# Weights kept as split parts in DRAM, or split anew in every group of tokens

### What does this kernel compute?

```python
p = rms_norm(x, norm_g) @ w_in                    # 1024 -> 5376 columns
aq, ak, av, ag, bq, bfg, bi, bg, ma, mb = split_projection(p)
...                                               # window attention (a), gated recurrence (b)
ya = (attn_o * silu(ag)) @ w_ba
yb = (rn * silu(bg)) @ w_bb
merged = sigmoid(ma) * ya + sigmoid(mb) * yb
y = rms_norm(x + merged @ w_o, final_norm_g)
```

### What does the change do?

Only the units of the first three blocks (six units) are stored in group 0 and loaded as parts later. All other plain, branch and output units are loaded raw in every group and split anew by ScalarE and VectorE, at the same steps of a group at which group 0 does it. Counts of splits (`split_no`) and the list of units whose split TensorE waits for (`MADE`) follow.

```diff
-MADE = {(g, *name) for g in range(GROUPS) for name in NAMES if g == 0 or name[0] in OP}
-KEEP = [name for name in NAMES if name[0] not in OP]
+KEEP = [name for name in NAMES if name[0] not in OP and name[0] < FIRST]
+AGAIN = [name for name in NAMES if name not in KEEP]
+MADE = {(g, *name) for g in range(GROUPS) for name in (AGAIN if g else NAMES)}
...
-    return n + 1 if g == 0 else UNITS + (g - 1) * NO + n - 2 * NP + 1
+    return n + 1 if g == 0 else UNITS + (g - 1) * len(AGAIN) + AGAIN.index(NAMES[n]) + 1
...
-            if g:
+            if (name, i) in KEEP and g:
                 sp.dma_start(w_unit[h][:].bitcast(F32), parts[PART[name, i]]).then_inc(w_landed[h], 16)
             else:
                 sp.dma_start(w_raw[h][:], w[name, :, 4 * i:4 * i + 4, :]).then_inc(w_landed[h], 16)
...
-        def high(b):
+        def high(b, g=0):
 
             for i in range(2):
-                u = 0, b, i
+                u = g, b, i
...
-                if g == 0 and FIRST <= b < NB and (b < NP or BLOCK[n] >= NP):
-                    high(b)
-                    keep_to(PART[b, 0] - 2)
+                if FIRST <= b < NB and (b < NP or BLOCK[n] >= NP):
+                    high(b, g)
+                    if g == 0:
+                        keep_to(PART[b, 0] - 2)
...
                 elif kind == "fetch":
+                    high(BLOCK[f"wab{a}"], g)
                     if g == 0:
-                        high(BLOCK[f"wab{a}"])
                         keep_to(PART[BLOCK[f"wab{a}"], 0] - 2)
```

### What does the profiler show before the change?

The page is one execution under the profiler, slowest core; times in us unless marked ns, Lnnn a source line. Parts: engine busy times, 40 slices in busy tenths (PEclk is TensorE's granted clock), DMA queues, the critical chain, the costliest instruction groups (busy, mean ns, idle before and its releaser), DMA issues.

```text
span 1544.6 us, 24749 instructions
## 1 busy us (share of the span) xinstructions
PE 1507.8 (98%) x9727; PEld 1455.9 (94%) x9727; DVE 1064.9 (69%) x1821; ACT 603.0 (39%) x1291; POOL 40.0 (3%) x24
## 2 busy tenths in 40 slices
PE   6999999999999999999999999999999999999996
PEld 5999889999999999999999999999999999999996
DVE  5577779887777655676878766654567687975624
ACT  5345653444226413464234420531345424441022
POOL 2000001000001000000100000100000010000000
PEclk9999999999999999999999999999999999999998
DMA  4743334322666653222212274545322221225452
GB/s 160 263 168 140 136 137 157 140 82 82 232 244 246 245 184 127 96 83 90 109 59 83 83 257 137 201 154 184 136 86 83 105 95 58 83 82 177 137 198 75
DMA packets 86035, 216.07 MB, mean 140 GB/s; under 512 B 10528, under 2 KB 27680, under 8 KB 85920
## 3 DMA queue, kind: packets, MB, share of 16 engines
q1 hardware_dynamic: 67920, 165.98, 31.4%
q10 hardware_dynamic: 18000, 48.51, 8.2%
HBM read 157.31 MB, written 57.15 MB: 139 GB/s over the span
## 4 chain that ended last, share of the span: by engine, by line
PE 86%; DVE 9%; ACT 3%; issue 1%; DMA 0%; ACTq 0%; DVEq 0%
PE bank L1391 26%; PE bank L1393 25%; PE bank L1392 25%; PE bank L1596 2%; PE bank L1522 1%; PE bank L1592 1%; PE bank L1540 1%; PE bank L1554 1%; PE bank L1564 1%; PE bank L1578 1%; DVE w_unit L1049 1%; DVE rs L1236 1%; PE bank L1531 1%; DVE x_acc L993 1%; DVE x_raw L1006 1%
## 5 line engine op out<-in xcount | busy, mean ns | idle before, releaser
L1391 PE MATMUL bank<-x_hi,w_unit 128*128 128x320 f32 (+2 forms) x1680 | 552.6, 329 | 8.3 <-ACT raw L807 3.5
L1393 PE MATMUL bank<-x_hi,w_unit 128*128 128x320 f32 (+2 forms) x1680 | 542.4, 323 | 0.0
L1392 PE MATMUL bank<-x_lo,w_unit 128*128 128x320 f32 (+2 forms) x1680 | 541.9, 323 | 0.0
L1391 PEld LDWEIGHTS bank<-x_hi,w_unit 128*128 128x128 f32 x1680 | 316.4, 188 | 18.3 <-issue 7.0
L1392 PEld LDWEIGHTS bank<-x_lo,w_unit 128*128 128x128 f32 x1680 | 316.6, 188 | 0.4
L1393 PEld LDWEIGHTS bank<-x_hi,w_unit 128*128 128x128 f32 x1680 | 316.3, 188 | 0.0
L1391 PE MATMUL bank<-m_hi,w_unit 128*128 128x384 f32 (+1 forms) x384 | 125.8, 328 | 1.1 <-DVE w_unit L1049 1.1
L1393 PE MATMUL bank<-m_hi,w_unit 128*128 128x384 f32 (+1 forms) x384 | 123.8, 322 | 0.0
L1392 PE MATMUL bank<-m_lo,w_unit 128*128 128x384 f32 (+1 forms) x384 | 123.8, 322 | 0.0
L1049 DVE TENSOR_TENSOR w_unit<-w_raw,w_unit 128x512 fp32r<-128x512 f32 x124 | 84.4, 687 | 30.9 <-ACT w_unit L704 20.1
L1049 DVE TENSOR_TENSOR w_unit<-raw,w_unit 128x512 fp32r<-128x512 f32 x105 | 71.4, 689 | 23.4 <-ACT w_unit L704 23.0
(11 more groups left out here) (214 smaller groups left out, 2531.1 us busy)
## 6 DMA issues: line engine op xcount, KB each, us to landing
w_unit<-w_parts SPq DMA_DIRECT2D x176, 512.0 KB, 4.0
w_parts<-w_unit ACTq DMA_DIRECT2D x88, 512.0 KB, 3.8
w_raw<-in_w SPq DMA_DIRECT2D x88, 256.0 KB, 3.3
raw<-in_w SPq DMA_DIRECT2D x84, 256.0 KB, 4.0
res<-in_x_t SPq DMA_DIRECT2D x12, 704.0 KB, 6.8
x_raw<-in_x_t SPq DMA_DIRECT2D x12, 384.0 KB, 7.6
out_y<-res SPq DMA_DIRECT2D x12, 384.0 KB, 6.2
x_raw<-in_x_t SPq DMA_DIRECT2D x12, 320.0 KB, 6.0
```

Source lines behind the costliest of these rows:

```text
L1391: pe.matmul(out, w_h, m_h, start=first, stop=False, **more)
L1392: pe.matmul(out, w_h, m_l, start=False, stop=False, **more)
L1393: return pe.matmul(out, w_l, m_h, start=False, stop=last_of_bank, **more)
```

### How long did it take before?

| what | value |
|---|---|
| time, median of 3 runs | 1546.96 us (1546.81 to 1547.61) |
| the profiled execution: time, span | 1546.68 us, 1544.6 us |
| TensorE busy, share of the span | 1507.8 us, 98% |
| VectorE busy | 1064.9 us, 69% |
| ScalarE busy | 603.0 us, 39% |
| GpSimd busy | 40.0 us, 3% |
| mean granted TensorE clock | 0.995 of full speed |
| DMA traffic | 216.07 MB: 157.31 MB read, 57.15 MB written in HBM |
| loads of finished parts | 176 of 512 KB, 4.0 us to landing (median) |
| stores of finished parts | 88 of 512 KB, 3.8 us |
| raw loads of plain, branch and output units | 88 of 256 KB, 3.3 us |
| chain that ended last | TensorE 86%, VectorE 9%, ScalarE 3%, DMA 0% |

### What happened to the run time?

The edit cost 0.58% of the run time.

The kernel after takes 1555.67 us (median of 5 runs, 1555.46 to 1556.09) against 1546.81 us before (1546.51 to 1547.61): a ratio of 1.0058 with a 95% interval of 1.0048 to 1.0069, so 8.9 us slower.

The account below looks back on a forecast made before the run. TensorE was taken to bound the kernel. From 1546.96 us, 2.5 us were added for each of two later groups and 1 us taken off for the first group's stores: about 1551 us, range 1546 to 1557 us.

Parts of the forecast that it names:

- TensorE sets the time, and 86 MB less DMA traffic buys nothing.: Whole kernel: TensorE is busy 1507.8 of 1544.6 us; only its waits can change, and it does not wait for DMA queues.
- The first group, which splits everything, shows the price: at most 4.5 us for each later group, 9 us in all.: Between key rotations: first group 504.9 us, second 500.4 us; the 4.5 us between them hold the splits and the stores.
- Of that, about 2.5 us each will be paid.: Later groups: most of the first group's 3.4 us of waits for VectorE work and a late low part, about 2.5 us each.
- The first group, freed of its stores, gives back about 1 us.: First group: without stores, and ScalarE no longer waiting for a split before issuing each store, about 1 us less.
- The strongest way to the other side: The 4.5 us belong to stores; the first group regains most: about 1543 us; chance of faster by over 0.2%: 0.10.

### Why was the prediction right in direction and too small in size?

The main cause of the 8.9 us is the 164 low parts, subtractions of 0.69 us that VectorE now makes in groups 1 and 2, and where they stand in its order. With these alone left out, and everything else of the change in place, the kernel took 1546.88 us against 1546.47 us before. They delay a few VectorE steps that TensorE waits for: the mask of the recurrence scores, the state update, the squares of the read-out and, in group 1, a late output weight. With four blocks (8 of the 82 units), whose low parts stand just ahead of such steps, loaded as finished parts again, the kernel took 1550.46 us, and about half of the loss was gone. ScalarE's copies have a share of about 2 us: with them left out, and VectorE's work kept, the kernel took 1553.33 us. They cost by way of the low parts, which wait for them; without low parts they cost nothing that shows.

Point by point:

- *TensorE sets the time, and 86 MB less DMA traffic buys nothing.* Right. With the low parts left out the kernel had lost that traffic and gained 164 copies on ScalarE, and it ran within 0.4 us of the kernel before.
- *The first group, which splits everything, shows the price: at most 4.5 us for each later group, 9 us in all.* Right in kind, and nearly the answer. Group 1 grew by 5.0 us (500.4 to 505.4 us), half a microsecond over the bound, and group 2, to the end of the span, by 4.6 us. Why the bound was a little short is not tested; in the kernel before, the second group had longer waits of its own for the tile `sig` (1.9 us) than the first (1.3 us), which the difference of their lengths hides.
- *Of that, about 2.5 us each will be paid.* This is the step that failed, the mis-sized term. It summed three waits of the first group, 1.2, 1.1 and 1.1 us, and cut the sum further. But the later groups repeat the first one's order, so its waits came back whole: 4.1 us in group 1, with two shorter ones (0.7 us together) that stood in the trace of before and that the sum had left out, and 0.9 us more by which TensorE's products started later without a listed wait. The measured difference of two groups' lengths held nearly all of this already and should not have been discounted. So the loss forecast at 4 us came out at 8.9 us, close to the bound of 9 us.
- *The first group, freed of its stores, gives back about 1 us.* Wrong: from its key rotation to the next group's it took 504.9 us with 88 stores and 504.9 us with 6. The stores' issue and the reloads that waited for them cost TensorE nothing that shows.
- *The strongest way to the other side, that the stores and not the splits make the first group longer, for 1543 us.* It fell: without its stores the first group was no shorter, and the later groups, which now split, grew.

Not all of group 2's 4.6 us is due to the splits. Up to its last product with an output weight it lost 3.4 us (481.8 to 485.2 us after the key rotation), to the same recurrence waits; the late output weight isn't among them, since no next group's tokens are prepared there. The tail behind it grew from 14.8 to 16.0 us in the profiled execution. Of that, 0.74 us is the clock told of below, and 0.5 us passed behind VectorE's last step (3.3 us before, 3.8 us after); with the low parts left out the kernel took 3.8 us there too, so this isn't the splits' either. The start, 0.8 us shorter, makes up for most of both. The splits' own share in the two profiled executions is thus 5.0 and 3.4 us. Whether the timed runs had the same tail stays open.

VectorE was busy 75% of the span, TensorE 97%, and yet VectorE's order cost nearly all of the 8.9 us. The Trainium skill, in "TensorE: Matmul & The Clock Gate", section "Architectural detail: the array is 16× 32×32, not 1× 128×128", calls the queues of ScalarE and VectorE strictly first in, first out. The trace agrees: VectorE, without idle time, made a 0.69 us weight subtraction whose product was blocks away, and TensorE then waited 1.1 us for the state update behind it. The Trainium skill gives, in "VectorE: DVE Perf Modes", section "The TRN2 errata — SBUF-src ops pay a fixed extra latency per instruction", 691 ns for a float32 `tensor_tensor` add of 512 elements; the mean of 288 subtractions of that size here is 686 ns.

### What carries over to other kernels?

Where one pass of a loop already does what the change would do in all of them, take the whole difference in length between the passes as the price, and take off only a wait that the trace shows to fall away in a later pass, as the late output weight did in the last group. On a kernel bound by TensorE, work moved to a helper engine isn't priced by that engine's share of busy time, but by whether it stands ahead of a step that TensorE waits for; a few units at such places can cost half of the loss. Saving DMA traffic that no one waits for gave nothing back here: 86 MB less, within 0.4 us.

### What did the runs show of the hardware that had not been expected?

At the end of the program TensorE waits 2.8 us for the last sum of squares and then runs two small matmuls. First the kernel before, then the kernel after, around these two (stretch us, length, busy us (count) of TensorE, weight load, VectorE, ScalarE, GpSimd; granted clock, DMA share, GB/s):

```profile
1533.00:1534.50 1.50, 0.91 (x2) 0.30 (x2) 0.22 (x1) 0.41 (x2) 0.00 (x0) 1.00 0.02 6
```

```profile
1540.50:1543.00 2.50, 1.65 (x2) 0.50 (x2) 0.28 (x1) 0.68 (x2) 0.00 (x0) 0.50 0.00 1
```

After the same wait of 2.8 us, behind the same products, the granted clock was 1.00 (2.4 GHz) in one execution and 0.50 (1.2 GHz) in the other, and the two matmuls took 0.91 and 1.65 us. The profiled executions of all four experiments had 0.91 us. So 0.74 us of the difference between the two spans belong to the moment at which the clock fell, and not to the splits.

At the start the clock worked the other way. In both executions TensorE waits 3.5 us for `raw` and then multiplies without a pause, at a granted clock of 0.50 (1.2 GHz) at first. The same microsecond of both, first before, then after:

```profile
39.00:40.00 1.00, 1.00 (x5) 1.00 (x4) 0.00 (x0) 0.00 (x0) 0.00 (x0) 0.50 0.00 0
```

```profile
39.00:40.00 1.00, 1.00 (x8) 1.00 (x7) 0.00 (x0) 0.00 (x0) 0.00 (x0) 1.00 0.00 0
```

Back at 1.00 (2.4 GHz) earlier, the execution after reached its first key rotation at 41.9 us in place of 42.7 us. It isn't the missing stores: with the low parts left out, and the same stores missing, the first key rotation came at 42.6 us. The two moments nearly cancel, 0.8 us against 0.74 us.
